# Key/value product of a hybrid decoder layer: one four-pass product, or three single-pass products of high and low parts

## The chip, the cores and the metric

The kernel runs on the 8 cores of one Trainium2 chip. Each core does 256 of the 2048 query positions; keys and values are worked out by every core for the whole sequence. A time is the device time, in microseconds, of the slowest core.

## The reference, cut to what matters

A layer of depth one: layer norm, one input projection, three mixers side by side (an S5 state space, a gated linear recurrence, an attention over the 256 best keys that an indexer picks), one output projection, then a gated feed-forward part. The change touches this much of it:

```
h = layer_norm(x, ln_emb_g, ln_emb_b)
proj = h @ w_in[i]
u_s5, x_rg, g_rg, q, k, v, qi, ki, wi = jnp.split(proj, pts, axis=-1)
k, ki = rope(k, cos, sin), rope(ki, cos, sin)
```

Per core the columns of k (128), ki (64) and v (128), 320 in all, are worked out for 16 tiles of 128 positions, each over 1024 input channels, in float32.

## The kernel before, in words

All five engines run one program each, written out by hand, and meet by semaphores. Nothing is planned by a scheduler: an engine does its list in order.

The sequence is taken in 8 blocks (`NB`) of 256 positions, two tiles each. For a block b of the key stage:

- SP loads two tiles of x into `x_tile` (`x_load`, L402) and later writes the transposed block to memory (`h_spill`, L458) for the features stage. The load of `w_kv` (L446) is issued at 8.94 us.
- VectorE takes the statistics of the two tiles (`norm_tiles`, L1024: L1017, L1022), GpSimd turns the variance into the inverse root with an addition and a power (`norm`, L503: L505, L508), and VectorE scales each tile with it (L1032).
- TensorE transposes the scaled tiles (`block_turn`, L1578, instructions on L1588). ScalarE takes them out of PSUM with scale and bias of the layer norm into `hT[b % 2]`, a half of `area_a` (`h_block`, L725, instructions on L721; for the first block `normed_turn`, L694).
- TensorE multiplies: for each of the two tiles g and each of 8 channel slices k, `whole(bank[g % 2][:, 0:320], hT..., w_kv_t[:, k, :])` (L1661, the instruction is on L1603). Each such float32 multiplication shows as two records in the trace, so a tile has 16 records.
- VectorE rotates the 192 key columns (`rope`, L1037: L1048 and L1049 read PSUM and a table, L1055 adds two SBUF tiles), ScalarE copies the 128 value columns (L767).
- TensorE transposes the rotated keys (`key_turn`, L1646), ScalarE writes their high part (`key_high`, L758, instruction on L711), and VectorE the low part (`low_key`, L1198, instruction on L1204).

VectorE's list in the stage (L1216 to L1233) is, for each b: norm the two tiles of block b + 2 (while there is one), then for g = 2b and 2b + 1 wait for the product, rotate, `low_key(g - 1)`; behind g = 3, 5 and 7 it builds the powers (`s5_powers`), behind g = 9, 11 and 13 the phases (`s5_phases`) of the S5 part, six products or sums of two tiles at a time (L1073 to L1078).

TensorE's list (L1650 to L1664) is, for each b: `block_turn(b + 1)`, wait for block b out of PSUM, then for each of the two tiles the product and the turn of the keys of the tile before. GpSimd has nothing in this stage but the norms, one loop over all 18 tiles (L543). It made the causal mask ahead of them, at the start of the kernel (L537 to L540); VectorE adds it in the first indexer job (L1246).

Ahead of the stage stand the query and index-query products of the own tiles, their rotation (`rope` with 8 heads, L1184 and L1214), the turns of the index queries with `high` on ScalarE (L711) and `low_query` on VectorE (L1194), the norm of tiles 4 and 5 (L1187), and a chain of some 60 small operations on VectorE (`s5_constants` and `rg_constants`). Behind it stand the indexer's 48 jobs (L1690 on TensorE, L780 on ScalarE, L1246 and L1252 on VectorE), which start when the last key tile is split.

The kernel has the three-product form already in other stages: `product` (L1592 to L1596) multiplies high by high, high by low and low by high, and takes operands of type float32r, each one record in the trace. For the output weights ScalarE writes the high part (L906) and GpSimd or VectorE the low part (`split_until` L661, instruction L668; L1436).

Of the kernel before, what the change touches and what calls it, by code (L numbers as in the profile page):

```python
# [16 lines left out]
P = 128  # L17
CORES = 8
D = 1024
KT = D // P  # L20
# [145 lines left out]
def trunk_kernel(nc, x_seq, x_own, p_own, positions, consts, blocks, gate_blocks, glu_w,  # L166
# [7 lines left out]
    with ExitStack() as ctx:  # L174
        def sb(name, shape, dt=f32):
            return ctx.enter_context(nc.sbuf_tensor(name, shape, dt))
# [7 lines left out]
        def sem(name):  # L184
            return ctx.enter_context(nc.semaphore(name))
# [10 lines left out]
        scores = sb("scores", [P, 3072])  # L196
        ring = sb("ring", [P, RING, CH])
# [5 lines left out]
        hits = [sb("hits_short", [P, WIDTH[0]], f16), hits_long]  # L203
# [28 lines left out]
        causal = sb("causal", [P, WIDTH[0]])  # L232
        short_low = sb("short_low", [P, WIDTH[0]])
        decay_twice = sb("decay_twice", [P, 1024])
# [19 lines left out]
        w_kv_t = area_d[:, 0:2560].rearrange("p (k n) -> p k n", k=KT)  # L254
        w_qi_t = area_l[:, 0:KT * QI_N].rearrange("p (k n) -> p k n", k=KT)
# [76 lines left out]
        h_turned, h_taken = sem("h_turned"), sem("h_taken")  # L332
        turned, turn_free = sem("turned"), [sem("turn_free0"), sem("turn_free1")]
# [168 lines left out]
        def _(pool):  # L502
# [33 lines left out]
            pool.memset(short_beta[:, HALF_BITS:HALF_BITS + 1], 0.5 - 2.0 ** (HALF_BITS - 1))  # L536
            pool.memset(causal[:, :], 0.0).then_inc(mask_ready, 1)  # L537
# [3 lines left out]


            for n in range(GT):  # L543
                pool.wait_ge(aggr_done, n + 1)
                norm(n, slice(n % 4, n % 4 + 1))
# [142 lines left out]
        def _(act):  # L688
# [36 lines left out]
            def h_block(b):  # L725
                if b >= 2:

                    act.wait_ge(kv_ready, R * (b - 1))
                    act.wait_ge(h_spilled, 16 * (b - 1))
                for k in range(4):  # L730
                    if b:
                        normed_block(b, k)
                    else:
                        normed_turn(("h", 0, k), hT[0], 2 * k, 0)

# [16 lines left out]

            h_block(0)
# [804 lines left out]
        def _(pe):  # L1558
# [82 lines left out]
            pe.wait_ge(kv_loaded, 16)  # L1641
# [8 lines left out]
            for b in range(NB):  # L1650
                if b + 1 < NB:
                    block_turn(b + 1)
                for k in (2, 3):
                    pe.wait_ge(*h_consumed(b, k))
                for g in (2 * b, 2 * b + 1):
# [3 lines left out]
                    for k in range(KT):  # L1659
                        at = (g % 2) * P  # L1660
                        ins = whole(bank[g % 2][:, 0:320], hT[b % 2][:, k, at:at + P], w_kv_t[:, k, :], k == 0, k == KT - 1)  # L1661
# [383 lines left out]
```

## Time and profile before

| | us |
|---|---|
| runs of the kernel before | 777.16, 793.4, 774.85; median 777.16 |
| the profiled execution | 780.63 |
| its span, slowest core (core 1) | 778.8 (the cores: 771.1 to 778.8) |
| TensorE busy | 692.6 (89%) |
| VectorE busy | 464.1 (60%) |
| ScalarE busy | 377.8 (49%) |
| GpSimd busy | 364.3 (47%) |

All rows below are of core 1 in the profiled execution. Times in a timeline count from the start of the span. Engines: PE is TensorE's matrix multiplication, DVE is VectorE, ACT ScalarE, POOL GpSimd, SPq the queue in which SP starts transfers. Over the span TensorE is the busiest engine, but shares over the span mix stages with different limits. The key stage goes from about 57 to 181 us.

### The profile page before, as it was taken

The numbers are of one execution on the slowest core, as the hardware profiler recorded it, in microseconds if no ns is written. First come the engines' busy times: TensorE is split into PE (matmuls) and PEld (weight loads), VectorE is DVE, ScalarE is ACT, GpSimd is POOL, SyncE is SP. The second block draws the span as 40 slices with busy tenths as digits, with TensorE's granted clock in tenths as the row PEclk, the third lists the DMA queues.
The fourth block names the chain that finished last, engine by engine and source line by source line (L and its number), as shares of the span: only waits on it lengthen the run. The fifth ranks groups of instructions, "written<-read, shape, count | busy, mean of one in ns | idle before, by whom it ended". The sixth has DMA issues, their size and how long they took to land.

```text
span 778.8 us, 9127 instructions; the slowest of 8 cores (771.1 to 778.8 us)
## 1 busy us (share of the span) xinstructions
PE 692.6 (89%) x3236; PEld 549.9 (71%) x3236; DVE 464.1 (60%) x842; ACT 377.8 (49%) x668; POOL 364.3 (47%) x339
## 2 busy tenths in 40 slices
PE   3998998899989999998387898789799999999994
PEld 2655765667868888886265676677677888888883
DVE  5866688878998669999778776424412111111114
ACT  3132423316765888886363345633644334443441
POOL 3111121100014577889704333514357688888883
PEclk9887887788878888999579999999999999999998
DMA  8834453153001111110402000158445455555501
GB/s 268 308 109 109 156 164 113 55 162 109 0 1 55 54 55 55 55 55 15 94 1 81 1 1 1 39 141 285 165 136 185 145 189 189 189 186 192 189 27 55
DMA packets 22493, 85.46 MB, mean 110 GB/s; under 512 B 2608, under 2 KB 5040, under 8 KB 19760
## 3 DMA queue, kind: packets, MB, share of 16 engines
q1 hardware_dynamic: 22448, 84.88, 33.8%
q8 instruction: 26, 0.43, 0.2%
q14 instruction: 19, 0.16, 0.1%
HBM read 73.33 MB, written 9.44 MB: 106 GB/s over the span
## 4 chain that ended last, share of the span: by engine, by line
PE 64%; DVE 13%; POOL 11%; ACT 5%; issue 4%; DMA 2%; POOLq 0%; SPq 0%; DVEq 0%; ACTq 0%
PE bank L1603 26%; PE bank L1594 9%; PE bank L1596 9%; PE bank L1595 9%; PE bank L1569 5%; PE bank L1690 3%; POOL area_d L559 2%; PE bank L1743 2%; DVE stats L1017 2%; POOL rstd L508 1%; DMA scores<-in_p_own 1%; POOL area_l_parts L668 1%; POOL area_d L581 1%; POOL decay_twice L609 1%; ACT area_b L915 1%
## 5 line engine op out<-in xcount | busy, mean ns | idle before, releaser
L1603 PE MATMUL bank<-area_a,area_b 128*128 128x256 f32 x512 | 126.7, 413 | 0.0
L1603 PEld LDWEIGHTS bank<-area_a,area_b 128*128 128x128 f32 x512 | 107.0, 210 | 17.2
L668 POOL TENSOR_TENSOR area_l_parts<-area_b,area_l_parts 128x1024 fp32r<-128x1024 f32 x36 | 85.5, 2400 | 31.6 <-ACT area_l_parts L906 31.6
L668 POOL TENSOR_TENSOR area_l_parts<-area_c,area_l_parts 128x1024 fp32r<-128x1024 f32 x34 | 81.7, 2430 | 21.4 <-ACT area_l_parts L906 21.4
L1603 PE MATMUL bank<-area_d,area_a 128*128 128x320 f32 x256 | 87.4, 505 | 0.0
L1594 PE MATMUL bank<-area_l_parts,keys_parts 128*128 128x512 f32 x208 | 83.0, 399 | 4.0 <-DVE area_l_parts L1436 2.6
L1596 PE MATMUL bank<-area_l_parts,keys_parts 128*128 128x512 f32 x208 | 81.6, 392 | 0.0
L1595 PE MATMUL bank<-area_l_parts,keys_parts 128*128 128x512 f32 x208 | 81.6, 392 | 0.0
L1278 DVE TENSOR_SCALAR_CACHE_REDUCE hits_long<-scores,cand_i 128x2048 f16<-128x2048 f32 x31 | 72.7, 2346 | 1.0
L1603 PEld LDWEIGHTS bank<-area_d,area_a 128*128 128x128 f32 x256 | 56.2, 225 | 24.2 <-issue 0.6
L1523 DVE SCALAR_TENSOR_TENSOR area_d<-area_d,bank 128x256 f32<-128x256 f32 x22 | 9.3, 421 | 101.1 <-ACT area_d L991 101.0
L505 POOL TENSOR_SCALAR var_eps<-mv 128x1 f32<-128x1 f32 (+1 forms) x19 | 4.2, 221 | 130.5 <-DVE mv L1022 130.5
L1569 PE MATMUL bank<-ident,area_b 128*128 128x128 f32 x224 | 38.6, 305 | 21.0 <-DVE area_b L1032 11.9
L706 ACT ACTIVATE area_c<-bank 128x512 f32<-128x512 f32 x48 | 27.7, 593 | 54.1 <-PE bank L1569 54.1
L1569 PEld LDWEIGHTS bank<-ident,area_b 128*128 128x128 f32 x224 | 29.8, 156 | 34.1 <-issue 18.8
L1594 PEld LDWEIGHTS bank<-area_l_parts,keys_parts 128*128 128x128 f32 x208 | 39.4, 190 | 12.7 <-DVE area_l_parts L1436 3.0
L906 ACT ACTIVATE area_l_parts<-area_c 128x1024 fp32r<-128x1024 f32 x36 | 37.0, 1055 | 20.5 <-PE bank L1594 20.5
L1596 PEld LDWEIGHTS bank<-area_l_parts,keys_parts 128*128 128x128 f32 x208 | 39.4, 189 | 8.5
L1743 PE MATMUL bank<-keys_parts,area_e_parts 128*128 128x512 f32 x96 | 37.1, 478 | 9.4 <-DVE part_max L1402 9.4
L906 ACT ACTIVATE area_l_parts<-area_b 128x1024 fp32r<-128x1024 f32 x38 | 38.6, 1053 | 13.7 <-PE bank L1594 13.7
L1595 PEld LDWEIGHTS bank<-area_l_parts,keys_parts 128*128 128x128 f32 x208 | 39.5, 190 | 7.9
L767 ACT ACTIVATE vals<-bank 128x128 f32<-128x128 f32 x16 | 4.4, 278 | 81.6 <-DVE area_d L1049 81.6
(316 smaller groups left out, 1489.9 us busy)
## 6 DMA issues: line engine op xcount, KB each, us to landing
area_b<-in_ffn_w_up SPq DMA_DIRECT2D x22, 512.0 KB, 3.6
area_c<-in_ffn_w_up SPq DMA_DIRECT2D x22, 512.0 KB, 3.5
area_b<-in_x_seq SPq DMA_DIRECT2D x16, 512.0 KB, 8.2
h_spill<-area_a SPq DMA_DIRECT2D x8, 1024.0 KB, 6.0
area_a<-h_spill SPq DMA_DIRECT2D x8, 1024.0 KB, 5.8
area_b<-in_ffn_w_down SPq DMA_DIRECT2D x12, 512.0 KB, 3.2
area_c<-in_ffn_w_down SPq DMA_DIRECT2D x10, 512.0 KB, 3.4
ring<-in_w_out SPq DMA_DIRECT2D x8, 512.0 KB, 5.2
```

What stands on the lines that cost most here:

```text
L559: ins = pool.tensor_scalar(dst[:, c, :], at, by, 1.0, ALU.mult, ALU.mult)
L668: pool.tensor_tensor(low, ring_of(m)[0], high.bitcast(f32), ALU.subtract).then_inc(split_low, 1)
L706: act.activation(dst, src, ACT.Copy, **kw).then_inc(turn_free[TURN[label] % 2], 1)
L906: act.activation(pairs[m % PAIRS][0], src, ACT.Copy).then_inc(split_high, 1)
L1278: return dve.tensor_scalar(hits_long[:, :], score[1], threshold, 0.0, ALU.is_ge, ALU.add, accum_out=count[:, 1:2])
L1569: ins = pe.transpose(tbank[t % 2][:, i * P:(i + 1) * P], src, ident[:, :])
L1594: first = pe.matmul(dst, left[0], right[0], start=start, stop=False)
L1595: pe.matmul(dst, left[0], right[1], start=False, stop=False)
L1596: return first, pe.matmul(dst, left[1], right[0], start=False, stop=stop)
L1603: return pe.matmul(dst, left, right, start=start, stop=stop)
L1690: ins = pe.matmul(bank[n % 4][:, :], iq_set[:, m, h, r * P:(r + 1) * P], key_cols[:, 2, a:a + UNIT], start=(m == 0), stop=(m == 1))
L1743: ins = pe.matmul(bank[job % 2][:, 0:n], q_set[:, m, h, r * P:(r + 1) * P], key_cols[:, h // 4, a:a + n], start=(m == 0), stop=(m == 1))
```

## The change

The product of the key stage is made from high and low parts in three single passes per slice. New are:

- `low_weights` (GpSimd) and four copies by ScalarE, once: the high parts of `w_kv` are float32r copies in space that is free at that time, and the low parts, `w_kv` minus high, take the place of `w_kv` itself.
- in `h_block` (ScalarE), behind every second slice pair: a copy of 1024 columns of the block into float32r, the high part; so two per block.
- `low_block(b)` (GpSimd): two subtractions of 1024 columns, block minus high part, for each block.
- GpSimd's loop over the norms is written out so that `low_block(b + 1)` stands behind the norm of block b + 2.
- the causal mask is made behind the last product, since its space holds high parts of the weights until then.
- TensorE waits for the low parts of the weights once and for those of each block, and calls `product` instead of `whole`.

```
+        kv_halves = [(0, causal_parts[:, 0:960]), (960, ring_parts[:, NRAW % RING, 0:960]),
+                     (1920, hits_short_parts[:, 0:KV_N]), (2240, area_d_parts[:, 6400:6400 + KV_N])]
...
+        h_halves = [area_a[:, 1024 * i:1024 * (i + 1)] for i in range(4)]
+        h_high_at = [area_l_parts[:, 1024 * i:1024 * (i + 1)] for i in range(4)]
+        h_low_at = [short_low_parts[:, :], decay_twice_parts[:, :], scores_parts[:, 0:1024], scores_parts[:, 1024:2048]]
...
+            def norm_tile(n):
+                pool.wait_ge(aggr_done, n + 1)
+                norm(n, slice(n % 4, n % 4 + 1))
+            def low_weights():
+                for i, (at, high) in enumerate(kv_halves):
+                    pool.wait_ge(kv_high, i + 1)
+                    n = high.shape[1]
+                    pool.tensor_tensor(area_d_parts[:, at:at + n], area_d[:, at:at + n], high.bitcast(f32), ALU.subtract
+                                       ).then_inc(kv_low, 1)
+            def low_block(b):
+                for i in (0, 1):
+                    at = 2 * (b % 2) + i
+                    pool.wait_ge(h_high, 2 * b + i + 1)
+                    pool.tensor_tensor(h_low_at[at], h_halves[at], h_high_at[at].bitcast(f32), ALU.subtract
+                                       ).then_inc(h_low, 1)
+            for n in range(R * 2):
+                norm_tile(n)
+            low_weights()
+            for n in range(R * 2, R * 3):
+                norm_tile(n)
+            low_block(0)
+            for b in range(NB):
+                if b + 2 < NB:
+                    for n in (R * (b + 3), R * (b + 3) + 1):
+                        norm_tile(n)
+                if b + 1 < NB:
+                    low_block(b + 1)
+            pool.wait_ge(kv_ready, TILES)
             pool.memset(causal[:, :], 0.0).then_inc(mask_ready, 1)
             pool.wait_ge(mask_ready, 1)
             pool.affine_select(out=causal[:, :], in_=causal[:, :], compare_op=ALU.is_ge, fill=NEG, base=PH - 1,
                                pattern=[[-1, WIDTH[0]]], channel_multiplier=PH).then_inc(mask_ready, 1)
-            for n in range(GT):
-                pool.wait_ge(aggr_done, n + 1)
-                norm(n, slice(n % 4, n % 4 + 1))
...
+                    if k % 2:
+                        at = 2 * (b % 2) + k // 2
+                        if b == 0 and k == 1:
+                            act.wait_ge(qi_ready, 2 * R)
+                        act.wait_ge(*h_consumed(b, k - 1))
+                        act.wait_ge(*h_consumed(b, k))
+                        act.activation(h_high_at[at], h_halves[at], ACT.Copy).then_inc(h_high, 1)
...
+            act.wait_ge(kv_loaded, 16)
+            for at, high_part in kv_halves:
+                act.activation(high_part, area_d[:, at:at + high_part.shape[1]], ACT.Copy).then_inc(kv_high, 1)
             h_block(0)
...
-            pe.wait_ge(kv_loaded, 16)
+            pe.wait_ge(kv_low, len(kv_halves))
...
-                for k in (2, 3):
-                    pe.wait_ge(*h_consumed(b, k))
+                pe.wait_ge(h_low, 2 * b + 2)
...
-                        at = (g % 2) * P
-                        ins = whole(bank[g % 2][:, 0:320], hT[b % 2][:, k, at:at + P], w_kv_t[:, k, :], k == 0, k == KT - 1)
+                        half, at = 2 * (b % 2) + k // 4, OWN * (k % 4) + P * (g % 2)
+                        _, ins = product(bank[g % 2][:, 0:KV_N], [t[half][:, at:at + P] for t in (h_high_at, h_low_at)],
+                                         [t[k] for t in (kv_high_at, kv_low_at)], k == 0, k == KT - 1)
```

The copies and subtractions go through tiles that overlay older ones (`area_l`, `scores`, `short_low`, `decay_twice`, one ring buffer, `hits_short`, `causal`) at times when these hold nothing.

## Rows read from the trace of the kernel before

**Rows 1.** Busy time by stretches: each engine's busy us, granted clock, DMA share, GB/s
```profile
91.00:163.00 72.00, 65.07 (x247) 47.32 (x246) 62.60 (x135) 23.64 (x57) 7.87 (x16) 0.78 0.40 125
...
181.00:213.00 32.00, 32.00 (x122) 26.76 (x123) 29.62 (x44) 24.77 (x47) 0.00 (x0) 0.81 0.13 46
```

**Rows 2.** Waits of VectorE, 57 to 181 us: total us, times, longest
```profile
DVE area_d L1048 <- PE bank L1603: 12.8, 5, 4.0
```

**Rows 3.** The chain of waits in order of time: start us, us, what
```profile
76.11 2.10 PE bank L1588 x16
...
161.20 5.27 PE bank L1603 x16
...
191.26 1.57 PE bank L1690 x6
...
239.94 70.45 PE bank L1603 x272
```

**Rows 4.** Timeline of GpSimd, one norm: start us, us, instruction
```profile
99.58 0.57 POOL L508 TENSOR_TENSOR rstd<-var_eps,neg_half 128x1 f32<-128x1 f32 x1
...
100.43 0.98 POOL L508 TENSOR_TENSOR rstd<-var_eps,neg_half 128x1 f32<-128x1 f32 x1
```

**Rows 5.** Timeline of VectorE, the same norm and the first key tile behind it
```profile
96.61 2.47 DVE L1017 BATCH_NORM_STATS2 stats<-area_b 128x6 f32<-128x512 f32 x4
...
101.45 0.81 DVE L1032 TENSOR_SCALAR area_b<-area_b,mv,rstd 128x1024 f32<-128x1024 f32 x1 [0.45 <-POOL rstd L508]
102.30 0.36 DVE L1048 TENSOR_TENSOR area_d<-bank,cos_t 128x192 f32<-128x192 f32 x1
...
102.95 0.56 DVE L1055 TENSOR_TENSOR area_d<-area_d 128x384 f32<-128x384 f32 x1
...
104.24 0.36 DVE L1048 TENSOR_TENSOR area_d<-bank,cos_t 128x192 f32<-128x192 f32 x1
```

**Rows 6.** Timeline of GpSimd, later stages, beside work of VectorE
```profile
329.09 2.63 POOL L559 TENSOR_SCALAR area_d<-area_d,cst 128x256 f32<-128x256 f32 x4
...
554.12 2.47 POOL L668 TENSOR_TENSOR area_l_parts<-area_b,area_l_parts 128x1024 fp32r<-128x1024 f32 x1 [9.76 <-ACT area_l_parts L906]
556.55 3.38 POOL L668 TENSOR_TENSOR area_l_parts<-area_c,area_l_parts 128x1024 fp32r<-128x1024 f32 x1
```

**Rows 7.** Timeline of VectorE at the same places
```profile
326.37 0.16 DVE L1295 SCALAR_TENSOR_TENSOR cand_i<-drop_i,cand_i 128x1 int32<-128x1 int32 x1
...
329.14 0.42 DVE L1295 SCALAR_TENSOR_TENSOR cand_i<-drop_i,cand_i 128x1 int32<-128x1 int32 x1
...
555.03 2.65 DVE L1436 TENSOR_TENSOR area_l_parts<-area_b,area_l_parts 128x1024 fp32r<-128x1024 f32 x1 [0.67 <-ACT area_l_parts L906]
```

**Rows 8.** Costliest groups on the page: count, busy us, mean ns, idle before
```profile
L668 POOL TENSOR_TENSOR area_l_parts<-area_b,area_l_parts 128x1024 fp32r<-128x1024 f32 x36 | 85.5, 2400 | 31.6 <-ACT area_l_parts L906 31.6
...
L906 ACT ACTIVATE area_l_parts<-area_c 128x1024 fp32r<-128x1024 f32 x36 | 37.0, 1055 | 20.5 <-PE bank L1594 20.5
```

**Rows 9.** DMA issues, 0 to 80 us: count, KB each, us to landing
```profile
area_d<-in_w_kv SPq DMA_DIRECT2D x1, 1280.0 KB, 20.6
```

**Rows 10.** Timeline of VectorE ahead of the key stage
```profile
39.83 0.42 DVE L1048 TENSOR_TENSOR area_d<-bank,cos_t 128x256 f32<-128x256 f32 x1
...
50.84 0.68 DVE L1194 SCALAR_TENSOR_TENSOR area_e_parts<-bank,area_e_parts 128x512 fp32r<-128x512 f32 x1
...
58.16 0.69 DVE L1048 TENSOR_TENSOR area_d<-bank,cos_t 128x512 f32<-128x512 f32 x1
```

**Rows 11.** Timeline of VectorE at the end of the key stage
```profile
166.49 0.36 DVE L1048 TENSOR_TENSOR area_d<-bank,cos_t 128x192 f32<-128x192 f32 x1 [3.32 <-PE bank L1603]
...
180.38 0.56 DVE L1204 TENSOR_TENSOR keys_parts<-bank,keys_parts 64x384 fp32r<-64x384 f32 x1 [0.54 <-ACT keys_parts L711]
```

**Rows 12.** Timeline of GpSimd at the start: the mask's second half
```profile
4.60 1.04 POOL L539 TENSOR_SCALAR_AFFINE_SELECT causal<-causal 128x1024 f32<-128x1024 f32 x1
```

**Rows 13.** The page: granted clock in 40 slices of 19.5 us, tenths
```profile
PEclk9887887788878888999579999999999999999998
```

More of the change, by code:

```diff
@@ L195, in trunk_kernel @@
         vals = sb("vals", [P, TILES, P])
-        scores = sb("scores", [P, 3072])
-        ring = sb("ring", [P, RING, CH])
+        scores, scores_parts = sb_pair("scores", [P, 3072])
+        ring, ring_parts = sb_pair("ring", [P, RING, CH])
         own_hT = sb("own_hT", [P, KT, OWN])
@@ L202, in trunk_kernel @@
         hits_long = sb("hits_long", [P, WIDTH[1]], f16)
-        hits = [sb("hits_short", [P, WIDTH[0]], f16), hits_long]
+        with nc.sbuf_tensor("hits_short", [P, WIDTH[0]], f16) as hits_short:
+            pass
+        hits_short_parts = sb("hits_short_parts", [P, WIDTH[0] // 2], f32r)
+        hits = [hits_short, hits_long]
         ident = sb("ident", [P, P])
@@ L231, in trunk_kernel @@
         key_i, cand_i, drop_i = (sb(n, [P, 1], i32) for n in ("key_i", "cand_i", "drop_i"))
-        causal = sb("causal", [P, WIDTH[0]])
-        short_low = sb("short_low", [P, WIDTH[0]])
-        decay_twice = sb("decay_twice", [P, 1024])
+        causal, causal_parts = sb_pair("causal", [P, WIDTH[0]])
+        short_low, short_low_parts = sb_pair("short_low", [P, WIDTH[0]])
+        decay_twice, decay_twice_parts = sb_pair("decay_twice", [P, 1024])
         short_beta, short_sum, short_sign = (sb(n, [P, 2 * HALF_BITS]) for n in ("short_beta", "short_sum", "short_sign"))
@@ L254, in trunk_kernel @@
         w_kv_t = area_d[:, 0:2560].rearrange("p (k n) -> p k n", k=KT)
+        kv_halves = [(0, causal_parts[:, 0:960]), (960, ring_parts[:, NRAW % RING, 0:960]),
+                     (1920, hits_short_parts[:, 0:KV_N]), (2240, area_d_parts[:, 6400:6400 + KV_N])]
+        kv_high_at = [dst[:, KV_N * i:KV_N * (i + 1)] for _, dst in kv_halves for i in range(dst.shape[1] // KV_N)]
+        kv_low_at = [area_d_parts[:, KV_N * i:KV_N * (i + 1)] for i in range(KT)]
+        h_halves = [area_a[:, 1024 * i:1024 * (i + 1)] for i in range(4)]
+        h_high_at = [area_l_parts[:, 1024 * i:1024 * (i + 1)] for i in range(4)]
+        h_low_at = [short_low_parts[:, :], decay_twice_parts[:, :], scores_parts[:, 0:1024], scores_parts[:, 1024:2048]]
         w_qi_t = area_l[:, 0:KT * QI_N].rearrange("p (k n) -> p k n", k=KT)
@@ L332, in trunk_kernel @@
         h_turned, h_taken = sem("h_turned"), sem("h_taken")
+        kv_high, kv_low, h_high, h_low = sem("kv_high"), sem("kv_low"), sem("h_high"), sem("h_low")
         turned, turn_free = sem("turned"), [sem("turn_free0"), sem("turn_free1")]
```

## The prediction

> **What bounds the kernel now.** The change lies in the key stage, so I read that stage and not the averages of the page. First the busy time by stretches, to see which engine has room where. TensorE is busy 65 of 72 us between 91 and 163 us, but VectorE is busy 62.6 of those 72 too, at a granted clock of 0.78, while ScalarE (24 us) and GpSimd (8 us) have room [rows 1]. Two engines near full say little about which one sets the end, so next the waits of VectorE over the whole stage, 57 to 181 us: it waited for the key/value product five times, 12.8 us in all [rows 2]. By the timeline four of these waits (9.5 us) fall before 91 us and the last (3.3 us) at 166.5 us [rows 11]. Between 91 and 163 us VectorE never waits for TensorE. It goes through its own list: norm two tiles, rotate and split two key tiles, then a piece of the S5 powers or phases. TensorE is busy in the same stretch because its work happens to be almost as long, and it waits for VectorE's rotated keys.
>
> One turn of that list, around 100 us: norm begins at 96.61, its last scaling ends at 102.26, and a key tile takes 1.9 us (102.30 to 104.24) [rows 5]. With 4.35 to 7.5 us of S5 work a turn lasts about 14 to 17 us. Against it stands one turn of TensorE: 2.10 us of block transposes, two products of 5.27 us, some 0.7 us of key transposes, 13.3 us [rows 3].
>
> **The change, part by part.**
>
> *The product.* Each of 16 tiles had 16 matmul records of 0.329 us [rows 3]. 256-column records of the feature stage run at 0.259 (70.45/272), so the time goes by the columns, and the single-pass records of the indexer, 512 columns, run at 0.262 (1.57/6) [rows 3]. No row shows a single-pass matmul under 512 columns. Bounds: 0.164 if it goes by columns (0.262 x 320/512), 0.262 if a shorter one costs as much. I take 0.164, since the two-cycle records scale. A tile then takes 24 x 0.164 = 3.9 us, 1.3 less than 5.27; 16 tiles save 21 us of TensorE. At 0.262 it would be 6.3 us, and TensorE's turn 15.4 us, still under VectorE's new turn below. So either value matters little.
>
> *What that is worth.* Only the waits of VectorE can go: at most 12.8 us. Working through it with nothing added, about 5.1 us of the early ones go and 2.6 us of the last. That is 7.7 us, and it needs VectorE's own work unchanged.
>
> *High parts by ScalarE.* 1024 columns take 1.06 us [rows 8], two per block. ScalarE is two thirds idle [rows 1], and a block is taken a whole turn before it is needed. Cost 0; if that cover went, 2.1 us a block. They are also ahead of SP's spill and load of each block by 1.1 us; the loads are used a turn later: 0.
>
> *Low parts by GpSimd.* 1024 columns take 2.4 us [rows 8], two per block. In time alone it has room for 4.8. But GpSimd and VectorE shut each other out in some operations. A VectorE subtraction of two SBUF tiles (1.23 us when alone) begun at 555.03 while GpSimd had been subtracting since 554.12 took 2.65, and GpSimd's next, begun at 556.55, took 3.38 instead of 2.4: they ran one after the other [rows 6, 7]. A start 50 ns earlier decides: GpSimd began at 329.09, VectorE's one-element operation at 329.14 took 0.42 where it takes 0.16 [rows 6, 7]. And the scaling of a normed tile (L1032) is of this kind: the second power of each norm took 0.98 us instead of 0.57, because VectorE was scaling [rows 4].
>
> Where does low_block stand? Right behind the second power on GpSimd. That power ends at 101.41; VectorE's second scaling begins at 101.45 [rows 4, 5]. GpSimd's next instruction needs no answer from another engine, so its first subtraction takes the lock first: the scaling waits 2.4 us less 0.05, so 2.35. When it is done (0.81 us), GpSimd's second subtraction runs, and the sum in the rotation (L1055, two SBUF inputs), which comes 0.65 us after the scaling [rows 5], waits 2.4 - 0.65 = 1.75. **Together 4.1 us in each turn**, on the engine that sets the pace. Bounds: if the scaling gets in first, 1.75 and later 1.2, about 2.95; if both subtractions pass ahead, 4.8. I take 4.1, by the 50 ns rows.
>
> The Trainium skill ("SBUF — State Buffer", section "SBUF: two separate sides") calls it an exclusive lock, held for the full instruction, against VectorE operations in a two-port mode or with two SBUF inputs. By that rule the scaling is locked out by any GpSimd read; if it held only for two-input operations, a turn would lose about 2 us instead of 4.1.
>
> *Low weights.* Four subtractions, 2560 columns, 6 us at 2.4 per 1024. w_kv is issued at 8.94 and lands 20.6 us later [rows 9], so at 29.6; behind ScalarE's first 1 us they run from 31 to 37. VectorE is then in its chain of some 60 tiny constants, most with two SBUF inputs, which ends at 39.83 [rows 10]; one tiny operation fits between two subtractions. The chain ends 6 us later. The norm of tiles 4 and 5 follows, with low_block(0) behind its power: +2.35. The first query split, now at 50.84, comes at 59.4, +8.5. TensorE waits there, since a transpose bank comes free only by that split: its third query turn goes to 60.1, the last product piece to 62.8, the fourth split to 64.8. VectorE's own slack there is small: four splits of 0.69 and two copies fill 3.1 of the 7.3 us from 50.84 to 58.16, and the rest was waiting for just these turns. The query rotation, now at 58.16 [rows 10], starts at about 65.2: **+7.0**.
>
> *The stage, summed on VectorE.* From the query rotation to 91 us: two norms (+2.35 each) and two rotations (+1.75 each) are +8.2, and the 9.5 us of waits are gone, since TensorE is now ahead: **-1.3**. The four turns with a norm after that: 4 x 4.1 = **+16.4**. low_block(7) has no norm to stand behind, but falls into the phases, all two-input: +4.4, and the wait of 3.3 at 166.49 [rows 11] goes: **+1.1**. TensorE then idles some 6 us before the indexer and will start it at a lower granted clock, which can cost 0 to 3 us: **+1**. Sum +24.2.
>
> *The mask.* It leaves the start, where GpSimd waits anyhow: 0. Behind the last product it needs about 2 us, 1.04 of them for its second half [rows 12]; VectorE then still has two key tiles (4 us) ahead of it, and more now. Cost 0; without that cover 2. Its second half reads SBUF and may hold VectorE up to 1 us.
>
> Behind the stage nothing has slack to absorb it: the indexer starts when the last key is split (180.38) [rows 11], and everything follows from it. The profiled execution took 780.6 us (span 778.8), 3.4 above the median of 777.2. So 804.8 against its own time, and against the median 777.2 + 24.2 = **801 us**. Own range of this case 788 to 812: 2.95 in place of 4.1 in the seven places takes 8 away, an idle start that is better covered 5; 4.8 and a cold indexer add 7 to 11.
>
> **Rivals.**
> *A, partly absorbed (about 785).* The +7 of the start vanishes because TensorE and the DMAs have slack there, and a turn loses 2 to 3 us. For it: VectorE did wait 4.2 us (7.3 - 3.1) at that place. Against: its chain is unbroken from 28 to 51 us. 777 + 24 - 7 - 8 = 786: within 2%.
>
> *B, the lock costs next to nothing (769.5).* The low parts fall into bn_stats and PSUM-reading operations. Then only the waits go: -7.7. Against: their place in GpSimd's order is fixed behind the power.
>
> *C, faster (754): TensorE's clock.* The granted clock is at 7 or 8 tenths from 20 us through the key stage, the indexer and the features [rows 13], 0.81 in the indexer [rows 1], but the clock line stays at 9 tenths (0.9 or more) through the closing stage of dense single-pass products [rows 13]. If the four-pass records hold it down, it rises from about 66 us on. Then -7.7, the indexer -2.4 (32 us down to VectorE's 29.6 [rows 1]), and the features 70.45 x 0.19 = -13 [rows 3]: -23. It decides if the clock leaves 0.81 in the key stage and the features stay up. Against: the indexer is two thirds single-pass and stayed at 0.81 for 32 us.
>
> *D, the short single pass is not cheaper (about 804).* The change then does not save TensorE time; +3 for the early tiles.
>
> **How the numbers follow.** The forecast 0.57, D 0.05, A 0.14, B 0.13, C 0.11. 2% is about what a measurement of this kernel can tell: below 761.6 or above 792.7. The forecast's range lies above 792.7 but for its lower edge (0.03). Slower 0.57 + 0.05 - 0.03 = 0.59, within 0.14 + 0.13 + 0.03 = 0.30, faster 0.11. The range 768 to 812 takes in A, B and D and leaves out C and the top of the forecast.
>
> **What would show it.** Right: the second L1032 of each norm at about 3.2 us instead of 0.81 and the L1055 behind it near 2.3; tiny L1113-type operations of 1 to 2 us between 31 and 37 us; the query rotation near 65 us; no VectorE wait for the product after 90 us; the last key split near 204 us; TensorE records of the product at 0.164 us and TensorE idle for 6 us or more in each turn. Wrong: L1032 at 0.81 throughout (B), or a granted clock of 1.00 in the key stage and the features (C), or the rotation still near 58 us (A).

## The result and the profile after

The kernel after takes 795.01 us (median of four runs, 790.4 to 799.02), the kernel before beside it 776.0. The ratio is **1.0251, 95% interval 1.0157 to 1.0345**: slower, the whole interval lying above 1. Whether it is slower by more than 2% stays open, since the interval begins below 1.02. In some executions of every kernel here some pairs of cores show a lower granted clock and take some per cent longer; a time or a ratio given below is one of the other executions, unless it says otherwise. The prediction said 801 us in a range of 768 to 812, and "slower" with 0.59. The profiled execution took 798.66 us (span 796.9, core 2), against 780.63 (span 778.8).

In the new kernel's line numbers L1084 is the scaling of a normed tile (before L1032), L1100 and L1101 are the two products of the rotation (L1048, L1049), L1107 is its sum (L1055), L1246 and L1256 are the splits of queries and keys (L1194, L1204); L567 is `low_block`, L559 `low_weights`.

First the turn that [rows 4, 5] show of before, on VectorE, as a timeline of core 2 (start us, us, instruction, in brackets the idle time before it and who ended it):

```profile
105.29 0.81 DVE L1084 TENSOR_SCALAR area_b<-area_b,mv,rstd 128x1024 f32<-128x1024 f32 x1 [0.86 <-POOL rstd L519]
106.56 2.82 DVE L1084 TENSOR_SCALAR area_b<-area_b,mv,rstd 128x1024 f32<-128x1024 f32 x1 [0.46 <-POOL rstd L519]
109.41 0.36 DVE L1100 TENSOR_TENSOR area_d<-bank,cos_t 128x192 f32<-128x192 f32 x1
...
110.07 1.93 DVE L1107 TENSOR_TENSOR area_d<-area_d 128x384 f32<-128x384 f32 x1
...
113.27 0.56 DVE L1107 TENSOR_TENSOR area_d<-area_d 128x384 f32<-128x384 f32 x1
```

and GpSimd in the same stretch:

```profile
105.53 0.99 POOL L519 TENSOR_TENSOR rstd<-var_eps,neg_half 128x1 f32<-128x1 f32 x1
106.49 5.09 POOL L567 TENSOR_TENSOR scores_parts<-area_a,area_l_parts 128x1024 fp32r<-128x1024 f32 x2
```

The second scaling of the norm begins 0.07 us behind GpSimd's first subtraction and takes 2.82 us instead of 0.81. The rotation's sum of the first key tile meets the second subtraction and takes 1.93 instead of 0.56. The first scaling and the second tile's sum, with no subtraction beside them, have their old times. So a turn costs VectorE 2.01 + 1.37 = 3.4 us more. The products that read PSUM (0.36) are not touched.

The same at the start, where the four subtractions for the weights meet the tiny constants. GpSimd, then VectorE:

```profile
30.57 2.23 POOL L559 TENSOR_TENSOR area_d_parts<-area_d,causal_parts 128x960 fp32r<-128x960 f32 x1 [3.36 <-ACT causal_parts L804]
32.76 2.21 POOL L559 TENSOR_TENSOR area_d_parts<-area_d,ring_parts 128x960 fp32r<-128x960 f32 x1
```

```profile
30.41 0.17 DVE L1191 TENSOR_TENSOR cst<-cst 128x8 f32<-128x8 f32 x1
30.61 2.20 DVE L1192 TENSOR_TENSOR cst<-cst 128x8 f32<-128x8 f32 x1
32.85 2.14 DVE L1193 TENSOR_TENSOR cst<-cst 128x8 f32<-128x8 f32 x1
...
65.77 0.69 DVE L1100 TENSOR_TENSOR area_d<-bank,cos_t 128x512 f32<-128x512 f32 x1
...
175.15 2.76 DVE L1125 TENSOR_TENSOR area_l<-area_l 128x512 f32<-128x512 f32 x1
177.94 2.87 DVE L1126 TENSOR_TENSOR scores<-area_l 128x512 f32<-128x512 f32 x1
180.85 0.69 DVE L1127 TENSOR_TENSOR area_l<-area_l,scores 128x512 f32<-128x512 f32 x1
...
199.86 0.56 DVE L1256 TENSOR_TENSOR keys_parts<-bank,keys_parts 64x384 fp32r<-64x384 f32 x1 [0.82 <-ACT keys_parts L753]
```

An operation on 8 columns takes 2.20 us, since it stands behind a subtraction of 960. The query rotation starts at 65.77 (before 58.16 [rows 10]), `low_block(7)` holds two phase operations (2.76 and 2.87 where 0.69 is the rule), and the last key split ends at 200.42 (before 180.94 [rows 11]): **19.5 us later**. That is the whole loss: from there to the end of the span it is 796.9 - 200.4 = 596.5 us, and it was 778.8 - 180.9 = 597.9. Over the eight cores the last split ends at 196.9 to 202.2 us, before at 179.3 to 181.7.

The waits of VectorE, 57 to 200 us, against [rows 2]: the row that waited for the product 12.8 us is gone on core 2 (cores 0 and 1 have one such wait left, of 0.6 and 0.8 us).

```profile
DVE area_b L1084 <- POOL rstd L519: 8.3, 13, 0.9
DVE area_e_parts L1246 <- ACT area_e_parts L753: 4.9, 2, 3.6
DVE keys_parts L1256 <- ACT keys_parts L753: 0.8, 1, 0.8
```

Busy time by stretches (each engine's busy us, then granted clock, DMA share, GB/s), the same stretch of the stage as in [rows 1] and a short one behind a locked turn:

```profile
91.00:163.00 72.00, 49.38 (x288) 47.95 (x287) 64.18 (x116) 28.55 (x56) 24.00 (x21) 0.74 0.37 119
106.00:116.00 10.00, 3.95 (x20) 3.95 (x20) 9.15 (x12) 3.29 (x9) 5.58 (x3) 0.60 0.18 54
```

TensorE's busy time fell from 65 to 49 of 72 us, but nothing waits for it. In each turn it stands still (by TensorE's timeline 7.37 us before 112.05) and its granted clock falls, 0.60 as a mean over these ten microseconds. When it goes on, three single passes stand where two records stood:

```profile
116.51 0.34 PE L1646 MATMUL bank<-causal_parts,area_l_parts 128*128 128x320 f32 x1
116.67 0.34 PE L1647 MATMUL bank<-area_d_parts,area_l_parts 128*128 128x320 f32 x1
116.83 0.33 PE L1648 MATMUL bank<-causal_parts,scores_parts 128*128 128x320 f32 x1
117.00 0.33 PE L1646 MATMUL bank<-causal_parts,area_l_parts 128*128 128x320 f32 x1
```

They start 0.163 us apart (0.49 for a slice), at a granted clock of 0.81; their own 0.34 is pipelined. The product is as cheap as hoped, 3.9 us a tile instead of 5.27.

### The profile page after: what moved, and what is told of

Read it like the earlier page. It is cut to its first block, busy times and chain, and to the rows that moved or that the text cites. A ratio compares the mean times of both kernels' runs of the same rounds, so it can differ in the third digit from the quotient of the medians.

```text
span 796.9 us, 9431 instructions; the slowest of 8 cores (782.3 to 796.9 us)
## 1 busy us (share of the span) xinstructions
PE 683.5 (86%) x3364; PEld 564.8 (71%) x3364; DVE 494.1 (62%) x842; ACT 398.2 (50%) x688; POOL 409.6 (51%) x359
## 4 chain that ended last, share of the span: by engine, by line
PE 59%; DVE 22%; POOL 8%; issue 5%; ACT 4%; DMA 2%; POOLq 0%; SPq 0%; DVEq 0%; ACTq 0%
PE bank L1655 23%; PE bank L1646 9%; PE bank L1648 9%; PE bank L1647 9%; PE bank L1621 3%; PE bank L1742 3%; DVE stats L1069 3%; PE bank L1795 2%; DVE area_d L1107 2%; POOL rstd L519 2%; POOL area_d L601 2%; DVE area_d L1100 1%; DVE scores L1126 1%; POOL area_l_parts L710 1%; DMA scores<-in_p_own 1%
## 5 line engine op out<-in xcount | busy, mean ns | idle before, releaser
L1655 PE MATMUL bank<-area_a,area_b 128*128 128x256 f32 x512 | 133.9, 431 | 0.0
L1655 PEld LDWEIGHTS bank<-area_a,area_b 128*128 128x128 f32 x512 | 112.0, 219 | 19.6
L1621 PE MATMUL bank<-ident,area_d 128*128 128x128 f32 x108 | 19.8, 309 | 39.9 <-DVE area_d L1107 37.3
L1621 PEld LDWEIGHTS bank<-ident,area_d 128*128 128x128 f32 x108 | 14.2, 154 | 44.6 <-DVE area_d L1107 39.7
L1454 DVE CUSTOM_DVE_ANT_0 area_b<-bank,scores 128x512 f32<-128x512 f32 x48 | 32.3, 686 | 18.0 <-PE bank L1795 17.7
```

The source lines that it names most:

```text
L1454: dve.tensor_tensor_reduce(prob[u % 2][:, a:a + n], bank[job % 2][:, 0:n], score[r][:, a:a + n], 1.0, NEG, ALU.add, ALU.max, accum_out=par ...
L1621: ins = pe.transpose(tbank[t % 2][:, i * P:(i + 1) * P], src, ident[:, :])
L1655: return pe.matmul(dst, left, right, start=start, stop=stop)
```

## The experiments

The theory after this reading, **A**: GpSimd's subtractions lock VectorE out of operations on SBUF, and VectorE's list sets the length of the stage. The rival, **B**: the new product, TensorE's lower clock or the copies of ScalarE cost the time. The measure used below is the end of the last key split, since the time from there to the end moved by some 15 us with the granted clock, whatever the kernel (more on that under the unchanged kernels).

### No part made by GpSimd

```
-                pool.tensor_tensor(h_low_at[at], h_halves[at], h_high_at[at].bitcast(f32), ALU.subtract ...
+                        act.activation(h_low_at[at], h_high_at[at].bitcast(f32), ACT.Copy).then_inc(h_low, 1)
```
and the same for the weights.

> GpSimd makes none of the low parts; ScalarE writes a second copy of the high part in their place, so the low parts of this kernel hold the high ones and its key/value product is not the reference's; the count and the size of the passes stay those of the kernel after. Theory A (the lock between GpSimd's subtractions and VectorE is what costs): the second L1084 of each norm is back at about 0.8 us and L1107 at about 0.56, the tiny constants at 0.17, the query rotation starts near 58 to 60 us, VectorE waits less for the product than in the kernel before, the last key split comes near 173 to 178 us, and the time is 757 to 772 us. Rival B (three passes, the colder TensorE or the copies of ScalarE are what costs): last key split above 190 us and time above 788 us. Rival C (a mixture): between them.

What this kernel leaves out is the low parts: it is there for its times only. The timeline of VectorE, one norm and the first key tile (core 2), and the last split:

```profile
93.84 0.81 DVE L1085 TENSOR_SCALAR area_b<-area_b,mv,rstd 128x1024 f32<-128x1024 f32 x1 [0.86 <-POOL rstd L519]
95.11 0.81 DVE L1085 TENSOR_SCALAR area_b<-area_b,mv,rstd 128x1024 f32<-128x1024 f32 x1 [0.45 <-POOL rstd L519]
...
96.61 0.56 DVE L1108 TENSOR_TENSOR area_d<-area_d 128x384 f32<-128x384 f32 x1
...
171.97 0.56 DVE L1257 TENSOR_TENSOR keys_parts<-bank,keys_parts 64x384 fp32r<-64x384 f32 x1 [0.83 <-ACT keys_parts L749]
```

Every held operation is back at its old time, the last split ends at 172.5 us, 27.9 us ahead of the kernel after and 8.4 ahead of the kernel before, with the passes and ScalarE's work unchanged or more. The runs took 760.6 to 764.0 us, beside a kernel before of 770.7 and 778.7. B falls. What three passes can save while VectorE has the rest of its list is these 8 us on such cores: its waits for the product went from 12.8 to 4.4 us. Of the 8.4 us, 1.8 are there already at the query rotation (56.37 against 58.16 [rows 10]); the stage itself gives 6.6.

### All parts made, none used

```
-                        _, ins = product(bank[g % 2][:, 0:KV_N], ...
+                        ins = whole(bank[g % 2][:, 0:KV_N], hT[b % 2][:, k, P * (g % 2):P * (g % 2) + P], w_kv_t[:, k, :], k == 0, k == KT - 1)
```

> All high and low parts are made as in the kernel after, but the product is the four-pass one of the kernel before (the low parts of the weights are written over their high parts, and nobody reads any part). Theory A (the lock): the long operations of VectorE stay at 2.8 and 1.9 us, last key split near 200 to 206 us, time 795 to 808 us. Rival B (the passes): time within 1% of the kernel before, 770 to 785. On the clock: if the four-pass product of the key stage holds the granted clock at 0.81, all cores stay at 0.81 through indexer and features, as before; if idle time of TensorE lets it rise, some cores reach 1.00 there as in the kernel after.

VectorE's timeline on core 0:

```profile
107.14 2.82 DVE L1084 TENSOR_SCALAR area_b<-area_b,mv,rstd 128x1024 f32<-128x1024 f32 x1 [0.45 <-POOL rstd L519]
...
110.64 1.93 DVE L1107 TENSOR_TENSOR area_d<-area_d 128x384 f32<-128x384 f32 x1
...
200.39 0.56 DVE L1256 TENSOR_TENSOR keys_parts<-bank,keys_parts 64x384 fp32r<-64x384 f32 x1 [0.82 <-ACT keys_parts L753]
```

2.82, 1.93, and a last split at 200.95: the kernel after to half a microsecond, with the old product (over the cores 199.7 to 203.8, against 196.9 to 202.2). Time 792.4 to 799.3 us. The preparation costs it all; the product itself neither costs nor, in its company, saves anything that can be told. What was expected of the clock is answered too. The stretch from 240 to 300 us, core 0 and then core 5 of this one execution:

```profile
240.00:300.00 60.00, 57.86 (x232) 49.28 (x232) 51.18 (x75) 45.69 (x100) 29.83 (x43) 0.79 0.10 36
```

```profile
240.00:300.00 60.00, 56.58 (x265) 49.61 (x266) 51.93 (x76) 50.04 (x107) 35.66 (x49) 0.95 0.14 53
```

With the four-pass product in the key stage the granted clock of the features is 0.79 on one core and 0.95 on another, so a high one does not need the single-pass product.

### Only the weights' subtractions moved

```
-            low_weights()
             for n in range(R * 2, R * 3):
                 norm_tile(n)
+            low_weights()
             low_block(0)
```

> Complete computation. The kernel after with only the four subtractions for the weights moved, behind the norm of tiles 4 and 5. Theory A (they cost the start about 5 us by locking the chain of tiny constants): the chain ends at 40 us again and the index-query rotation starts 5 us earlier; the subtractions now fall beside the four query splits, which read PSUM, and VectorE's query rotation starts 3 to 6 us earlier than in the kernel after (60 to 63 us), last key split 195 to 198 us. Rival B (the start has slack and the 5 us come back as a wait for TensorE): rotation within 1 us of 65 us and last key split at 199 to 202 us.

Three rows of VectorE, core 0:

```profile
60.28 1.10 DVE L1202 COPY area_l<-cst 128x8 f32<-128x8 f32 x1
...
61.62 0.69 DVE L1100 TENSOR_TENSOR area_d<-bank,cos_t 128x512 f32<-128x512 f32 x1
...
195.98 0.56 DVE L1256 TENSOR_TENSOR keys_parts<-bank,keys_parts 64x384 fp32r<-64x384 f32 x1 [0.47 <-ACT keys_parts L753]
```

The index-query rotation starts at 40.05 instead of 44.96 (the unchanged kernel after, same core of another run), the query rotation at 61.62 instead of 64.68, the last split ends at 196.54 instead of 199.87. So of the 4.9 us that the constants lose, 3.1 reach the query rotation and 3.3 the end of the stage. Of the rest, 1.1 us came back as waiting for ScalarE's high parts of the queries (4.8 us instead of 3.7), and 0.9 us because GpSimd is busy later now: a copy of 8 columns ahead of the rotation takes 1.10 us instead of 0.17. These are A's numbers. The runs took 785.3 and 787.2 us, 1.015 times the kernel before (0.993 to 1.036).

### The first subtraction beside bn_stats; then the second one by VectorE

GpSimd's first half of a block is held back until VectorE enters the statistics of the next norm; the subtractions of the weights are moved too, behind those of the first block:

```
+                    if b + 2 < NB:
+                        in_stats(b)
+                    low_half(b + 1, 0)
...
-                    low_block(b + 1)
+                    low_half(b + 1, 1)
```

> Complete computation. Same work as the kernel after; GpSimd's first subtraction of a block is put beside VectorE's bn_stats of the next norm, the second stays behind the norm's power, and the weights' low parts are moved behind the norm of tiles 4 and 5 and the first half block. Theory A (the lock bites only where a subtraction meets an operation of VectorE that can be locked): about 2.0 us less per turn, the chain of tiny constants is unhindered, last key split near 184 to 190 us, time 772 to 786 us. Rival B (the cost is spread, whatever is done at the same time): bn_stats grows by as much as the others shrink, last key split stays near 200, time above 790.

GpSimd and then VectorE, core 2:

```profile
111.47 2.39 POOL L574 TENSOR_TENSOR short_low_parts<-area_a,area_l_parts 128x1024 fp32r<-128x1024 f32 x1 [8.91 <-DVE area_c L1156]
...
116.15 2.34 POOL L574 TENSOR_TENSOR decay_twice_parts<-area_a,area_l_parts 128x1024 fp32r<-128x1024 f32 x1
```

```profile
111.37 2.47 DVE L1095 BATCH_NORM_STATS2 stats<-area_b 128x6 f32<-128x512 f32 x4
...
116.22 2.83 DVE L1110 TENSOR_SCALAR area_b<-area_b,mv,rstd 128x1024 f32<-128x1024 f32 x1 [0.46 <-POOL rstd L519]
...
119.73 0.56 DVE L1133 TENSOR_TENSOR area_d<-area_d 128x384 f32<-128x384 f32 x1
```

The four statistics take 2.47 us, as in [rows 5], with a whole subtraction beside them: nothing is held there. The sum is back at 0.56. What is left is the one scaling behind the power, 2.82 to 2.87 in each of the six turns, and the two phase operations that the last block meets, still on core 2:

```profile
163.80 2.77 DVE L1151 TENSOR_TENSOR area_l<-area_l 128x512 f32<-128x512 f32 x1
166.61 2.77 DVE L1152 TENSOR_TENSOR scores<-area_l 128x512 f32<-128x512 f32 x1
```

Last split 189.0 us (188.9 to 190.9 over the cores), inside A's 184 to 190 on five cores and up to 0.9 above it on three; its one run to compare took 777.6. The gain in a turn was put at 2.0 us and is 1.4, since the sum is relieved and not the scaling. The start gives 6.7 (query rotation at 59.11 instead of 65.77), the six sums 8.4; 2.3 us are lost again where the first scaling of a norm waits 3.13 us for GpSimd instead of 0.86, and 1.1 as a wait for the product.

In the next variant VectorE makes the second half itself (1.22 us) right behind the scaling, and GpSimd only the first:

```
+                dve.tensor_tensor(h_low_at[at], h_halves[at], h_high_at[at].bitcast(f32), ALU.subtract
+                                  ).then_inc(h_low_dve, 1)
```

> Complete computation. As the variant with the first half beside bn_stats, but the second subtraction of a block is done by VectorE itself at about 1.23 us. Theory A: per turn 1.2 us of VectorE instead of a lock of 3.4, waits for the product shorter; last key split near 178 to 184 us, time 763 to 780 us. Rival B (as above, cost spread over bn_stats): last key split above 188, time above 784.

Last split 185.1 us (core 2; over the cores 183.7 to 185.9), about 1 us above the 178 to 184 that A expected; time 773.7 to 774.8, against 770.7 and 778.7 of the kernel before in the same comparison. No difference can be told, and no gain. From the kernel without parts by GpSimd, 172.5, it is 3.3 us at the start (query rotation at 59.67 instead of 56.37, one of VectorE's eight halves among it) and seven times 1.22 = 8.5 to 184.3, which leaves nothing of the 8 us.

### The unchanged kernels once more, in a comparison of their own

> The kernel before, unchanged, profiled beside the others of this comparison, to see what its granted clock does here. If the granted clock of the feature stage belongs to the chip and not to the product, it is 1.00 in the feature stage of some cores here too, and the time lies between 755 and 780 us depending on it. If the four-pass product of the key stage holds the clock down, the features of all its cores stay at 0.81 until about 300 us as in the first profile, 770 to 781 us. Last key split at 181 us in both cases.

> The kernel after, unchanged, on the same chip. Last key split at 197 to 202 us on every core (+19 to +20 against the kernel before). If the clock behind the stage is the same as that of the kernel before here, the time is 19 to 21 us above it; if the single-pass product makes the clock rise earlier, the difference is 10 to 15 us.

The kernel before again, stretches of core 2, then of core 5, then core 1 of the first profile:

```profile
60.00:110.00 50.00, 46.78 (x178) 33.93 (x179) 33.90 (x68) 16.56 (x39) 5.91 (x12) 0.77 0.47 127
...
240.00:300.00 60.00, 57.07 (x258) 49.60 (x257) 52.12 (x71) 51.14 (x109) 42.39 (x54) 0.97 0.20 71
```

```profile
60.00:110.00 50.00, 44.41 (x194) 33.33 (x195) 37.90 (x76) 16.61 (x39) 6.75 (x15) 0.90 0.50 152
```

```profile
240.00:300.00 60.00, 60.00 (x230) 50.85 (x229) 45.46 (x64) 47.54 (x103) 39.23 (x51) 0.81 0.15 53
```

Two things are to be seen. In the feature stage the same code has a granted clock of 0.97 here and had 0.81 in the first profile. From the last split to the end of the span it is 762.8 - 181.4 = 581.4 us here and was 597.9 there. The kernel after shows both as well: 782.9 - 199.9 = 583.0 us on core 0 of this run, and in its first profile 0.96 on core 0 and 0.79 on core 2 between 240 and 300 us. So the clock there does not belong to the product. What sets it from one comparison to the next was not found. And in the key stage core 5 had 0.90 where core 2 had 0.77: VectorE's waits for the product were 6.8 us instead of 13.8, and the last split ended at 175.1 instead of 181.4 (cores 4 to 7: 174.9 to 176.1, where 181 was expected; cores 0 to 3: 179.7 to 181.4). The three-pass kernels depend less on it: without parts by GpSimd the last split ends at 172.5 to 173.9 us on cores 0 to 3 (granted clock 0.73 and 0.74 from 60 to 150 us) and at 171.4 to 173.0 on cores 4 to 7 (0.83). Against a kernel before at 0.90 three passes are therefore worth 2 to 5 us at the last split and not 8.

The spans of the cores were 757 to 763 before and 781 to 790 after, the times 764.6 to 771.1 us and 791.3 and 792.2 us: 20 us or more apart, and not the 10 to 15 of a clock that rises with the new product. The ratio came out as 1.022 (0.995 to 1.048), wide but around the first one. The unchanged kernel before, set against other runs of itself in the same way, came out as 0.989 (0.979 to 0.998), so an interval that leaves out 1 by so little tells no kernels apart. The last splits of the kernel after were 199.4 to 201.3 us, where 197 to 202 was expected.

### VectorE relieved, with three passes and with four

The norm's two scalings and the waits for GpSimd ahead of them (0.81 and 0.86, 0.81 and 0.46 in the timeline of after; the second pair in [rows 5]) are 2.9 us of a VectorE turn, 3.1 with the gaps. These four kernels give the scaling of tiles 6 to 17 to ScalarE (with a shift, minus mean times inverse root, by GpSimd). The first is built on the shared variant, the second on the kernel before:

```
+            def scale_tile(n):
+                act.wait_ge(shift_done, n - 5)
+                act.activation(x_tile[n % 4], x_tile[n % 4], ACT.Identity, bias=shift[:, n % 4:n % 4 + 1],
+                               scale=rstd[:, n % 4:n % 4 + 1]).then_inc(scaled, 1)
...
                     if g:
                         key_high(g - 1)
+                    if b + 2 < NB:
+                        scale_tile(R * (b + 3) + g % 2)
```

> Complete computation. The variant with the shared low parts, and on top of it ScalarE scales the normed tiles 6 to 17 (x times the inverse root plus a shift that GpSimd makes), one behind each copy of a key's high part. VectorE loses 2 x 0.81 us and two waits for GpSimd's power (1.0 and 0.46 us), 3.1 us in each of six turns. Theory A (VectorE's list sets the length of the stage as soon as nothing else holds it): last key split 166 to 174 us against 184 to 186 of the variant without this, time 752 to 764 us. Rival B (TensorE or ScalarE takes over as the bound, since the scaled tiles come later to the transposes): last key split 176 to 184 us, time 762 to 773.

> Complete computation. The kernel before with its four-pass product, and the same scaling by ScalarE. Theory A: VectorE is relieved by 3.1 us per turn, then TensorE's turn of 13.3 us sets the pace: last key split 172 to 177 us, 3 to 9 us later than with three passes, time 766 to 773 (or as much below the kernel before as 4 to 9 us). Rival B (three passes bring nothing even then): last key split at or below that of the three-pass variant with the same scaling.

Three passes: last split 177.7 us (core 2), 7.4 ahead of the variant without this, 764.6 and 765.4 us in its runs, where the kernel before had 764.6 to 772.7 (ratio 0.987, 0.962 to 1.013): level with it. Place and time lie in B's ranges, the place 4 us above A's. Four passes: both theories failed. 766 to 773 us were expected; the four runs took 779.1 to 799.4. On core 2 the last split ends at 193.0, 12 us later than in the kernel before, on cores 3 to 7 at 191.2 to 192.6, and on cores 0 and 1 of the same execution at 176.0 and 177.1. Its granted clock was 0.73 on core 2 from 60 to 150 us, and 0.86 and then 1.00 on core 0. TensorE's waits for the scaled tiles, on core 2 and then on core 0:

```profile
PE bank L1606 <- ACT area_b L766: 12.8, 6, 2.1
```

```profile
PE bank L1606 <- ACT area_b L766: 14.0, 6, 2.6
```

The block transposes waited six times for the second scaled tile, which I had put behind a key copy that comes late in the turn. The waits are as long on core 0, so they alone do not make the 17 us between these cores; what differs is the granted clock. Both tiles are therefore scaled in one go behind the first key copy. The three-pass kernel has a second edit, VectorE's half of the low part between the two key tiles:

```
-                        scale_tile(R * (b + 3) + g % 2)
+                    if b + 2 < NB and g % 2 == 0:
+                        for n in (R * (b + 3), R * (b + 3) + 1):
+                            scale_tile(n)
...
+                    if g % 2 == 0 and b + 1 < NB:
+                        low_second(b + 1)
```

> Complete computation. The variant with shared low parts and scaling by ScalarE, with both tiles scaled in one go behind the first key copy of a turn (TensorE's block transposes no longer wait for the second), and VectorE's half of the low part moved between the two key tiles. Theory A (the 14 us that VectorE waited for TensorE and ScalarE there were these two places): last key split 167 to 173 us against 177, time 3 to 9 us under the variant it is made from. Rival B (TensorE at its low granted clock between bursts is the bound): last key split within 2 us of 177.

> Complete computation. The kernel before, four-pass product, with both tiles scaled by ScalarE in one go. Theory A (the transposes waited for the second tile in the variant with the tiles apart, which cost TensorE's turn 2 to 3 us on cores at a granted clock near 0.8): last key split 172 to 180 us instead of 191 to 193 on such cores, and 3 to 9 us later than the three-pass variant. Rival B: still above 185 us on such cores, so something else holds TensorE.

The last splits, three passes on core 0, then four passes on core 0:

```profile
175.39 0.56 DVE L1304 TENSOR_TENSOR keys_parts<-bank,keys_parts 64x384 fp32r<-64x384 f32 x1 [0.83 <-ACT keys_parts L783]
```

```profile
176.02 0.56 DVE L1220 TENSOR_TENSOR keys_parts<-bank,keys_parts 64x384 fp32r<-64x384 f32 x1 [0.54 <-ACT keys_parts L717]
```

For the four-pass kernel A's place is right (176.6 in 172 to 180, the waits for the second tile down from 12.8 to 3.0 us). On cores 0 to 5, at a granted clock of 0.78 from 60 to 150 us, it is 175.1 to 176.6 where the kernel with the tiles apart had 191 to 193 at 0.73 and 0.74; on cores 6 and 7, at 0.92, it is 169.3 and 167.7 where that one had 176 and 177 at 0.92. So the place of the second tile was worth some 8 us at the higher clock and 16 at the lower one, more than the waits that went (9.8 us on core 0, 7.4 on core 7).

Its comparison is wrong: at the lower clock it is not 3 to 9 us behind the three-pass kernel but level with it. For that kernel B's place came out (176.0, within 2 us of 177) and A's did not, but B's reason is not borne out: the last splits are 175.8 and 176.0 on cores 0 and 1 at 0.73, and 174.1 to 177.1 on the others at 0.85 to 0.87. TensorE waited 9.9 us for scaled tiles and VectorE 9.3 us for the product. Where the three-pass kernel now loses was not taken apart further, nor its two edits from each other. Its time, 780.1 to 781.8 us, is that of two to four cores with spans of 777 to 780; its other cores had 755 to 764.

**The four-pass kernel with ScalarE's scaling is the best of the complete kernels here.** At the last split it is 4 to 5 us ahead of the kernel before at 0.78 and 7 at the higher clock; beside the three-pass kernel with the same scaling it is level at the lower clock and 7 us ahead at the higher. It took 761.3 to 762.1 us in three of four runs, against 771.2 and 778.7 of the kernel before beside it, ratio 0.983 (0.972 to 0.994). As the unchanged kernel gave 0.989 against itself, the ratio alone would not carry this. Its cores' spans are 749 to 760 us where those of the kernel before, at a like clock, were 757 to 763. The gain that these spans show is nearer to 1% than to 2%.

The runs side by side; the last column is the span less the last split:

| kernel, core of the profile | last split ends | from there to the end |
|---|---|---|
| before, core 1 | 180.9 | 597.9 |
| after, core 2 | 200.4 | 596.5 |
| parts unused, core 0 | 201.0 | 596.5 |
| before again, core 2 | 181.4 | 581.4 |
| after again, core 0 | 199.9 | 583.0 |
| no part by GpSimd, core 2 | 172.5 | 584.5 |
| weights later, core 0 | 196.5 | 584.9 |
| first half in the statistics, core 2 | 189.0 | 584.2 |
| shared, core 2 | 185.1 | 582.7 |
| shared and relieved, tiles apart, core 2 | 177.7 | 581.8 |
| before and relieved, tiles apart, core 4 | 191.2 | 582.5 |
| before and relieved, tiles apart, core 0 | 176.0 | 583.8 |
| shared and relieved, both tiles, core 0 | 176.0 | 583.4 |
| before and relieved, both tiles, core 0 | 176.6 | 580.4 |

## Why the prediction was right, point by point

**The product.** 0.164 us for a pass, taken because two-cycle records scale with columns, was measured as 0.163. Right, and as said it mattered little. Rival D is out.

**What that is worth.** 7.7 us of VectorE's waits if nothing is added. With GpSimd out of the way it was 8.4, of which 6.6 in the stage. Right for cores at this clock; where the kernel before runs at 0.90 there is less to gain. The kernel after has none of these waits left on core 2, as foretold, but pays for it elsewhere.

**ScalarE's copies: 0.** Right in the stage: the kernel without GpSimd's work has twice as many and is the fastest of the three-pass kernels at the last split.

**GpSimd's low parts, 4.1 us in a turn.** The mechanism, the place and even who goes first are as argued from the 50 ns row: GpSimd at 106.49, VectorE at 106.56. **The term was too large**: 3.4 us. I took the length of GpSimd's record (2.4) as the time for which VectorE is held. The scaling was held for 2.82 - 0.81 = 2.01, and the tiny operations for 2.03 beside a record of 2.23: the wait is 0.2 to 0.35 us shorter than the record. The scaling begins 0.06 to 0.07 us behind GpSimd, and what is held goes on 0.14 to 0.26 us before the end of GpSimd's record. The second subtraction then held the sum for 1.37 and not 1.75 in most turns (1.53 in the first). In the phases 2.07 + 2.18 = 4.25, against 4.4.

The Trainium skill ("SBUF — State Buffer", section "SBUF: two separate sides") speaks of an exclusive lock against two-port modes or two SBUF inputs. The trace agrees on what is held: the scaling has one large input and was held for 2.01 us, and the statistics were not held at all (2.47 us for four, beside a subtraction of 2.39). On how long, the section says the whole instruction, and here VectorE went on 0.14 to 0.26 us before the end of GpSimd's record; the measured wait is what a sum should take.

**Low weights, +7.0 at the query rotation.** Measured +7.6 (58.16 to 65.77). The constants lost 2.03 + 1.97 + two times 0.6, 5.2 us, where 6 stood, and the scaling of tile 5 another 2.0 where 2.35 stood. The alternative of rival A, slack that takes these 7 up, is out: of the 4.9 us that moving the weights gave back to the constants, only 1.1 went into waits.

**The stage.** Start 7.6, six turns with a norm at 3.38, 20.3, phases 4.25, waits -12.8: together 19.35, and 19.5 were measured; predicted were 7.0 + 24.6 + 4.4 - 12.8 = 23.2. The lock in the turns was 4.3 too high, the start 0.6 too low. TensorE's colder indexer was put at +1: 34.6 us between its first and last record on core 2, against 33.9 on core 1 of before.

**The mask: 0.** Right. Its second half (194.06 to 196.05, itself held by VectorE) cost one sum 0.06 us.

**The total.** Predicted +24.2, measured +18.1 in the spans (+19.0 in the medians). 3.7 of the 6.1 between them is the stage, by its lock, which was sized too large; for what follows it +1 was predicted and -1.4 measured. The latter was not traced to a cause; the clock behind the stage differed from core to core (0.96 on core 0 and 0.79 on core 2), and core 0's span is 8.3 us shorter with a last split 0.3 later. That the time fell into 768 to 812 says little, since that range takes in rivals A and B as well; the held operations, the last split (204 foretold, 200.4 measured) and the kernel without GpSimd's parts carry the mechanism.

**Rival C** (a rising clock). It was partly seen, cores at 0.96 in the features, and would have looked like its confirmation. The unchanged kernel before with 0.97 there took that away, and so did the four-pass product with 0.95 among the parts that nobody used. **Rival B** was priced at 769.5 for a lock that costs next to nothing; the kernel without GpSimd's parts is that case made real, 760.6 to 764.0 us where the kernel before took 770.7 and 778.7.

## What to carry to other kernels

Before work goes to an idle GpSimd, look in the timeline at what VectorE does in those very microseconds: one subtraction of 1024 columns cost VectorE 2.0 us where it met a scaling of 0.8, and nothing where it met bn_stats. Ask first which engine the rest waits for in the stage: 21 us taken off TensorE were worth at most 8, while giving ScalarE two scalings a turn, at the right place in its list, brought 4 to 7 with no new product at all, and at the wrong place lost 12 on most cores. Compare stages by a mark inside one execution where the clock behind them changes from run to run by 15 us.

## What the runs showed that was not expected

- VectorE waits 0.2 to 0.35 us less than GpSimd's record lasts, and an operation on 8 columns is held as long (2.03 us, by a subtraction of 960 columns) as one on 1024 (2.01, by one of 1024).
- The same kernel has a granted clock of 0.81 or of 0.97 in the feature stage, from one comparison to the next and from core to core, and took 16 us less with the higher one (597.9 and 581.4 us behind the last split).
- In the key stage of one execution the kernel before ran at 0.77 on core 2 and at 0.90 on core 5, which moved the last split from 181.4 to 175.1 us. In a stage in which VectorE looked like the only bound, TensorE's clock was still worth 6 us. With three passes it was worth about 1 us or less.
